# Mixer A's probabilities of two heads turned by VectorE in blocks, by way of a scratch in memory

## The chip, the cores and the metric

The kernel runs on one core of a Trainium2 chip: five engines with queues of their own (TensorE, VectorE, ScalarE, GpSimd, SyncE), on-chip memory of 128 partitions, a set of accumulator banks that TensorE writes, and 16 DMA engines that move data from and to the chip's large memory. The metric is the device time of one execution in microseconds (us).

## The reference

One layer of an encoder over 512 tokens of width 1024, float32. Two attention mixers work side by side on one projection of the normalised input; the change is in mixer A.

```python
def reference(x, norm1_g, w_in, b_gates, q_norm_g, k_norm_g, w_o_a, w_o_b, w_out,
              norm2_g, w_router, w_gate, w_up, w_down, normf_g):
    splits = np.cumsum([A_Q_W, A_KV_W, A_KV_W, B_W, B_W, B_W, D_MODEL])
    for l in range(DEPTH):
        h = rms_norm(x, norm1_g[l])
        z = jnp.einsum('bsd,dn->bsn', h, w_in[l])
        qa, ka, va, qb, kb, vb, ga, gb = jnp.split(z, splits, axis=-1)
        gate_a = jax.nn.sigmoid(ga + b_gates[l, :D_MODEL])
        gate_b = jax.nn.sigmoid(gb + b_gates[l, D_MODEL:])
        ya = jnp.einsum('bsc,cd->bsd', axial_gqa_attention(qa, ka, va, q_norm_g[l], k_norm_g[l]), w_o_a[l])
        yb = jnp.einsum('bsc,cd->bsd', dilated_window_attention(qb, kb, vb), w_o_b[l])
        x = x + jnp.einsum('bsc,cd->bsd', gate_a * ya + gate_b * yb, w_out[l])
        x = x + expert_choice_swiglu(rms_norm(x, norm2_g[l]), w_router[l], w_gate[l], w_up[l], w_down[l])
    return rms_norm(x, normf_g)
```

Mixer A has 8 query heads over 2 key and value heads of width 64. For each head it takes `softmax(q k^T) v` over all 512 tokens:

```python
        s = jnp.einsum('bqkgd,bskd->bkgqs', qb, k).astype(jnp.float32)
        p = jax.nn.softmax(s, axis=-1).astype(v.dtype)
        return jnp.einsum('bkgqs,bskd->bqkgd', p, v)
```

Mixer B has 12 heads in three dilated groups, and takes the distance of two tokens from the score. The experts are 16 gated units with 201 MB of weights.

## The kernel before

Each engine's queue is written out by hand; engines wait on each other by counting semaphores, and the order within a queue is fixed. The stages are: the norm and the projections by token; mixer A; mixer B; the gates and the output projections; the router; the experts in pairs, whose weights stream in through a ring of places; the last norm. float32 products are made of three products of rounded high and low parts, so every weight strip of 128 columns is loaded by SyncE into a ring of four homes (`w_raw`), rounded by ScalarE (`split_hi`) and subtracted by VectorE (`split_lo`). SyncE loads strip n when VectorE has split the strip that was in its home before (`wait_split`).

Mixer A is a loop over 32 units u, four token tiles c of each of 8 heads (`head, c = divmod(u, NT)`). The engines run it as a staggered pipeline.

TensorE, step u: scores of unit u+2 (two matmuls, three score banks in turn, so it waits for the exponential of unit u-1); at u = 9, 17 and 25 the product with the values of the pair of heads that is complete (`values_a`, 16 matmuls); some matmuls of the projection of mixer B (`fill` after the plan `A_FILL`); four transposes of the probabilities of unit u (`turn_probs`) into one of two banks. The last pair's values come in mixer B's first steps.

VectorE, step u: the row maximum of unit u's scores; for unit u-1 the reciprocal of the row sum and the multiplication of the probabilities with it (`norm_probs`); then halves of the projection of mixer B (`low_col`), weight splits (`A_LOWS`), the low half of a finished output (`low_o`, steps `O_LOW`).

ScalarE, step u: the exponential of unit u with its row sum (`soft_exp`); the copy of the turned unit u-2 into `pT` (`read_probs`), which for heads 2 to 7 waits until the values of the pair before are done; high halves of the projection (`high_col`), weight roundings, the high half of a finished output (`read_o`, steps `O_READ`).

`pT` holds two heads, the even one and the odd one, each as 128 keys by 4 key tiles by 512 tokens. `probs_a` are three buffers for the probabilities of a unit. Mixer B's distances (`dist`, 1.5 MB) go into the place of the first heads' queries and are loaded by ScalarE's queue at u = 24. VectorE copies the two far parts of tile 0 to `far` before mixer B begins, since it overwrites the far parts of each tile c with scores and distances added.

```python
            def read_probs(u):
                ...
                act_.wait_ge(probs_turned, u + 1)
                last = act_.activation(pT[:, head % 2, :, cols],
                                       tp[(0, 3)[u % 2]][:, :].rearrange("p (k i) -> p k i", i=P), ACT.Copy)
```

Of the kernel before, what the change touches and what calls it, by code (L numbers as in the profile page):

```python
# [27 lines left out]
ALU = mybir.AluOpType  # L28
# [6 lines left out]
P = 128  # L35
# [21 lines left out]

COL_A = 0
# [26 lines left out]
def encoder_block(nc, x, norm1_g, w_in, b_gates, q_norm_g, k_norm_g, w_o_a, w_o_b, w_out, norm2_g,  # L85
# [39 lines left out]
    pT = sb("pT", [2, NT, SEQ], W0)  # L125
    probs_a = [sb(f"probs_a{i}", [SEQ], W0 + 16 + 2 * i) for i in range(3)]
# [98 lines left out]
    with ExitStack() as ctx:  # L225
# [21 lines left out]
        rope_parts_in = sem("rope_parts_in")  # L247
        gains_in = sem("gains_in")
        x_tile_in = [sem(f"x_tile_in{c}") for c in range(NT)]
        dist_in = sem("dist_in")  # L250
# [27 lines left out]
        probs_turned = sem("probs_turned")  # L278
        pT_done = sem("pT_done")
# [113 lines left out]

        def wait_probs_free(eng, u):

            before = u - 3 if u < NA else max(u - 3, NA - 1)
            if before >= 0:
                eng.wait_ge(probs_turned, before + 1)
# [79 lines left out]
        O_READ, O_LOW = (10, 19, 26), (11, 21, NA)  # L478
# [94 lines left out]
        def _(sp):  # L573
# [201 lines left out]
        def _(act_):  # L775
# [40 lines left out]
            act_.dma_start(rope_in[:, :, :, :], rope).then_inc(rope_parts_in, 16)  # L816
            for dst, src in ((gq, q_norm_g), (gk, k_norm_g)):
                act_.dma_start(dst[:, :], src[0].partition_broadcast(P)).then_inc(rope_parts_in, 16)
# [77 lines left out]
            def read_probs(u):  # L896

                head, c = divmod(u, NT)
                cols = slice(P * c, P * c + P)
                if head >= 2:  # L900

                    act_.wait_ge(pv_done, head // 2)
                act_.wait_ge(probs_turned, u + 1)
                last = act_.activation(pT[:, head % 2, :, cols],  # L904
                                       tp[(0, 3)[u % 2]][:, :].rearrange("p (k i) -> p k i", i=P), ACT.Copy)
                if u >= NA:
                    last = act_.activation(pT_dil[:, head % 2, :, cols],
                                           tp[1][:, 0:2 * P].rearrange("p (g i) -> p g i", i=P), ACT.Copy)
                last.then_inc(pT_done, 1)

            def read_o(i):
                act_.wait_ge(pv_done, i + 1)
                act_.activation(oT_hi[:, i, :], tp[2][:, :], ACT.Copy).then_inc(o_hi_done, 1)
# [254 lines left out]
        def _(pe):  # L1168
# [180 lines left out]
            def turn_probs(u):  # L1349
                pe.wait_ge(probs_normed, u + 1)  # L1350
                if u >= NA:

                    pe.wait_ge(pT_done, u)
# [3 lines left out]
                elif u >= 2:  # L1357
                    pe.wait_ge(pT_done, u - 1)
                for k in range(NT):
                    t = pe.transpose(tp[(0, 3)[u % 2]][:, P * k:P * k + P],  # L1360
                                     probs_of(u)[:, P * k:P * k + P], ident[:, :])
                t.then_inc(probs_turned, 1)

            def values_a(i):

                pe.wait_ge(pT_done, 2 * NT * (i + 1))
                if i:
                    pe.wait_ge(o_lo_done, i)
                kv = 2 * i // (A_HEADS // A_KV)
                for k in range(NT):  # L1370
                    for hh in range(2):
                        mm = pe.matmul(tp[2][HD * hh:HD * hh + HD, :], vA[:, k, HD * kv:HD * kv + HD],  # L1372
                                       pT[:, hh, k, :], start=(k == 0), stop=(k == NT - 1))
                mm.then_inc(pv_done, 1)

            def values_b(hp):
                pe.wait_ge(pT_done, NA + 2 * NT * (hp + 1))
# [21 lines left out]
            for u in range(NA):  # L1399
                if u + 2 < NA:  # L1400
                    scores_a(u + 2)
                if u > 1 and u % (2 * NT) == 1:
                    values_a(u // (2 * NT) - 1)
                fill(A_FILL, u, cols_a, A_LEAD)
                turn_probs(u)
# [457 lines left out]
        def _(dve):  # L1863
# [49 lines left out]
            dve.wait_ge(rope_parts_in, 16 * 3)  # L1913
# [73 lines left out]
            def norm_probs(u, width):  # L1987
                dve.wait_ge(exp_done, u + 1)
                settle(dve.reciprocal(column(rinv, u), column(rsum, u)))
                p = probs_of(u)[:, 0:width]  # L1990
                dve.tensor_scalar(p, p, column(rinv, u), None, ALU.mult).then_inc(probs_normed, 1)

            def low_o(i):
                dve.wait_ge(o_hi_done, i + 1)
                dve.tensor_tensor(oT_lo[:, i, :], tp[2][:, :], oT_hi[:, i, :].bitcast(F32), ALU.subtract)\  # L1995
                    .then_inc(o_lo_done, 1)
# [19 lines left out]
            for u in range(NA + 5):  # L2016
# [19 lines left out]
            dve.wait_ge(dist_in, 16)  # L2036
            settle(dve.tensor_copy(far[:, :], dist[:, 0, SEQ:SEQ + 2 * P]))
            for hp in range(2):
# [6 lines left out]
                for u in range(first, end + 2):  # L2045
# [4 lines left out]
                    if u < end:  # L2050
# [3 lines left out]

                        dve.wait_ge(score_done, NA + 2 * (u - NA) + 1)
                        dve.tensor_tensor(dist[:, c, SEQ:SEQ + 2 * P],
                                          far_two[u % 2][:, 1, :, :].rearrange("p g n -> p (g n)"), far[:, :],
# [399 lines left out]
```

## Time and profile before

| what | value |
|---|---|
| median of 3 runs | 862.2 us (861.8 to 863.08) |
| the profiled execution: its time, its span | 863.15 us, 861.1 us |
| TensorE busy | 839.5 us (97%) |
| VectorE busy | 380.0 us (44%) |
| ScalarE busy | 264.3 us (31%) |
| mean granted clock of TensorE | 0.997 |
| moved by DMA | 239.19 MB, mean 278 GB/s |
| mixer A's loop | about 88 to 163 us of the span |

The span runs from the first to the last instruction of one profiled execution. Names are PE for TensorE, DVE for VectorE, ACT for ScalarE, SP for SyncE. TensorE's matmuls overlap, so their durations add up to more than the time they take; the chain of work gives each the time that it adds. A row's "idle before" is the time in which the engine stood still ahead of it, with what it waited for.

### The profile page before, as it was taken

The page shows a single profiled execution, that of the slowest core. Times are in us where ns is not written, and L with a number is a line of the kernel's source. Part 1 is how long each engine was busy: PE and PEld are TensorE (multiplying, and loading weights), DVE is VectorE, ACT ScalarE, POOL GpSimd, SP SyncE. Part 2 cuts the span into 40 slices and gives each one's busy share as a digit, 9 for nine tenths or more (in the row PEclk, how much of TensorE's full clock was granted, in tenths as well). Part 3 has the DMA queues.
Part 4 walks back from the last instruction along what each step waited for, and adds up shares of the span by engine and source line. Part 5 has one row for each costly group of instructions (what it writes and reads, how often), then busy time and mean ns, then how long its engine had stood idle before and what let it go on. Part 6 is the DMA issues. An engine that isn't in the chain of part 4 may idle for free.

```text
span 861.1 us, 10398 instructions
## 1 busy us (share of the span) xinstructions
PE 839.5 (97%) x4195; PEld 513.0 (60%) x4195; DVE 380.0 (44%) x666; ACT 264.3 (31%) x461; POOL 29.5 (3%) x51
## 2 busy tenths in 40 slices
PE   8999999999999999999999999999999988989996
PEld 7898866687878888888534343344433433334343
DVE  6377987797715254417312237223231321321351
ACT  6333876695624333226011010010100101001231
POOL 1050000000000000003000000000000000000010
PEclk9999999999999999999999999999999999999998
DMA  9730112023035235884899999999999999999996
GB/s 283 181 98 2 49 49 98 25 79 106 19 123 148 79 107 149 311 349 189 326 412 423 429 429 427 427 429 427 429 426 427 427 429 429 425 424 429 425 421 247
DMA packets 81490, 239.19 MB, mean 278 GB/s; under 512 B 8102, under 2 KB 63526, under 8 KB 65828
## 3 DMA queue, kind: packets, MB, share of 16 engines
q1 hardware_dynamic: 76016, 235.94, 69.5%
q10 hardware_dynamic: 5284, 2.09, 1.0%
q8 instruction: 33, 0.54, 0.3%
q0 software_dynamic: 144, 0.51, 0.1%
q14 instruction: 13, 0.11, 0.0%
HBM read 235.92 MB, written 2.62 MB: 277 GB/s over the span
## 4 chain that ended last, share of the span: by engine, by line
PE 88%; DMA 8%; DVE 1%; ACT 1%; issue 1%; POOLq 0%; POOL 0%; SPq 0%; DVEq 0%; ACTq 0%
PE psum L1660 21%; PE psum L1172 11%; PE psum L1692 11%; PE psum L1174 11%; PE psum L1173 11%; DMA wslot<-in_w_down 8%; PE psum L1617 3%; PE psum L1711 3%; PE psum L1360 2%; PE psum L1821 2%; PE psum L1329 2%; PE psum L1372 1%; PE psum L1672 1%; PE psum L1178 1%; PE psum L1625 1%; PE psum L1382 1%
## 5 line engine op out<-in xcount | busy, mean ns | idle before, releaser
L1660 PE MATMUL psum<-wslot,xinT 128*64 128x512 f32 x1000 | 222.1, 595 | 5.2 <-DMA wslot<-in_w_gate 2.4
L1660 PEld LDWEIGHTS psum<-wslot,xinT 128*64 128x64 f32 x1000 | 69.6, 137 | 142.8 <-issue 132.4
L1692 PE MATMUL psum<-wslot,actT 128*64 128x512 f32 x424 | 95.8, 596 | 3.9 <-DMA wslot<-in_w_down 3.9
L1172 PE MATMUL psum<-hT_hi,w_hi 128*128 128x512 f32 x208 | 82.4, 396 | 0.9 <-DVE oT_lo L1995 0.9
L1174 PE MATMUL psum<-hT_hi,w_lo 128*128 128x512 f32 x208 | 81.2, 391 | 0.0
L1173 PE MATMUL psum<-hT_lo,w_hi 128*128 128x512 f32 x208 | 81.1, 390 | 0.0
L1896 DVE TENSOR_TENSOR w_lo<-w_raw,w_hi 128x1024 fp32r<-128x1024 f32 (+1 forms) x46 | 52.9, 1174 | 44.6 <-ACT w_hi L808 44.4
L1692 PEld LDWEIGHTS psum<-wslot,actT 128*64 128x64 f32 x424 | 29.4, 137 | 59.8 <-issue 56.8
L1104 ACT ACTIVATE actT<-psum 128x512 f32<-128x512 f32 x16 | 9.6, 598 | 172.3 <-PE psum L1672 172.3
L2309 DVE TENSOR_TENSOR x<-x,psum 128x512 f32<-128x512 f32 x48 | 29.8, 683 | 58.7 <-PE psum L1711 58.6
L2299 DVE TENSOR_TENSOR y_lo<-psum,y_hi 64x512 fp32r<-64x512 f32 x28 | 19.3, 689 | 79.8 <-ACT y_hi L1114 79.3
L808 ACT ACTIVATE w_hi<-w_raw 128x1024 fp32r<-128x1024 f32 (+1 forms) x46 | 45.2, 1017 | 16.3 <-PE psum L1174 16.3
L1172 PEld LDWEIGHTS psum<-hT_hi,w_hi 128*128 128x128 f32 x208 | 39.0, 188 | 12.0 <-issue 2.8
L1174 PEld LDWEIGHTS psum<-hT_hi,w_lo 128*128 128x128 f32 x208 | 39.1, 188 | 8.5
L1173 PEld LDWEIGHTS psum<-hT_lo,w_hi 128*128 128x128 f32 x208 | 39.1, 188 | 7.9
L1099 ACT ACTIVATE act<-psum,slot_vals 128x512 f32<-128x512 f32 x16 | 11.0, 687 | 93.2 <-PE psum L1660 93.2
L2286 DVE SCALAR_TENSOR_TENSOR act<-psum,slot_vals,act 128x512 f32<-128x512 f32 x16 | 12.0, 750 | 59.1 <-ACT act L1099 59.0
L904 ACT ACTIVATE pT<-psum 128x512 f32<-128x512 f32 x48 | 28.5, 596 | 19.6 <-PE psum L1360 10.1
L1114 ACT ACTIVATE y_hi<-psum 64x512 fp32r<-64x512 f32 x28 | 16.5, 590 | 57.3 <-PE psum L1692 57.0
L1617 PE MATMUL psum<-xn,pick 128*128 128x512 f32 x120 | 29.4, 397 | 0.0
L2252 DVE TENSOR_TENSOR xinT<-psum,small 128x512 f32<-128x512 f32 x15 | 9.7, 687 | 40.0 <-PE psum L1625 40.0
L2292 DVE SCALAR_TENSOR_TENSOR act<-act,slot_fac,psum 128x512 f32<-128x512 f32 x16 | 12.0, 748 | 30.8 <-PE psum L1660 30.8
(287 smaller groups left out, 1307.2 us busy)
## 6 DMA issues: line engine op xcount, KB each, us to landing
wslot<-in_w_up SPq DMA_DIRECT2D x24, 2048.0 KB, 26.0
wslot<-in_w_gate SPq DMA_DIRECT2D x24, 2048.0 KB, 25.0
wslot<-in_w_down SPq DMA_DIRECT2D x22, 2048.0 KB, 23.7
w_raw<-in_w_in SPq DMA_DIRECT2D x34, 512.0 KB, 4.6
wslot<-in_w_up SPq DMA_DIRECT2D x15, 1024.0 KB, 11.2
wslot<-in_w_down SPq DMA_DIRECT2D x15, 1024.0 KB, 27.6
wslot<-in_w_gate SPq DMA_DIRECT2D x14, 1024.0 KB, 11.8
w_raw<-in_w_out SPq DMA_DIRECT2D x8, 512.0 KB, 4.9
```

Source lines behind the costliest of these rows:

```text
L808: act_.activation(hi, raw, ACT.Copy).then_inc(w_hi_done, 1)
L904: last = act_.activation(pT[:, head % 2, :, cols], tp[(0, 3)[u % 2]][:, :].rearrange("p (k i) -> p k i", i=P), ACT.Copy)
L1172: pe.matmul(out_, s_hi, m_hi, start=(k == 0), stop=False)
L1173: pe.matmul(out_, s_hi, m_lo, start=False, stop=False)
L1174: return pe.matmul(out_, s_lo, m_hi, start=False, stop=(k == n_k - 1))
L1617: mm = pe.matmul(bank[6 + f][:, :], pick[:, c, :, :], part[:, c, cols], start=(c == 0 and part is xn_hi), stop=(c == NT - 1 and part is xn ...
L1660: mm = pe.matmul(bank[2 * e + n][CAP * f:CAP * f + CAP, :], xinT[:, HALF * h + k, CAP * e:CAP * e + CAP], wslot[place_of(m)][:, k % PART, ...
L1692: mm = pe.matmul(bank[4 + e][CAP * f:CAP * f + CAP, :], actT[:, e, k, CAP * h:CAP * h + CAP], wslot[place_of(m)][:, k % PART, SEQ * f:SEQ ...
L1711: mm = pe.matmul(bank[added_bank(c, f)][:, :], give[:, p % 2, P * c:P * c + P], part[:, SEQ * f:SEQ * f + SEQ], start=(part is y_hi), stop ...
L1896: dve.tensor_tensor(lo, raw, hi.bitcast(F32), ALU.subtract).then_inc(w_split, 1)
L2299: dve.tensor_tensor(y_lo[rows, cols], bank[4 + e][CAP * f:CAP * f + CAP, :], y_hi[rows, cols].bitcast(F32), ALU.subtract).then_inc(y_lo_do ...
L2309: dve.tensor_tensor(part, part, bank[added_bank(c, f)][:, :], ALU.add).then_inc(added, 1)
```

## The change

Heads 2 and 4 of mixer A (`BLOCK_HEADS`) are no longer turned by TensorE. For their units VectorE takes only the reciprocal; ScalarE multiplies the probabilities with it (`scale_probs`, behind the exponential of the next unit); VectorE transposes the 16 blocks of 32 by 32 of the unit into a buffer `blocks` (`turn_blocks`, two steps behind). When four units of a head are there, SyncE writes `blocks` to a scratch in memory, waits for the write to land, and reads it back into `pT` in four parts of 32 partitions each, so that the rows of one key block come together (`move_blocks`). This stands in SyncE's queue ahead of the loads of strips 21 and 23; the load of the distances moves from ScalarE's queue to SyncE's, behind the second move.

`pT` of all heads of mixer A has its tokens in blocks now (q, c, s in place of c, q, s), so the copies into it and out of the product with the values reorder runs of 32. The values of heads 2 and 3 come at step 19 in place of 17, those of heads 4 and 5 at 26 in place of 25, and wait for the moves; `read_o` and `low_o` go with them. The copy to `far` comes at mixer B's second unit; the first three units read the far parts of the last tile in its place.

```diff
+            def move_blocks(n):
+                h = BLOCK_HEADS[n]
+                sp.wait_ge(blocks_turned, NT * (n + 1))
+                if n:
+                    wait_blocks_in(sp, n - 1)
+                sp.dma_start(turned_rows[n], blocks[:, :, :, :].rearrange("p q k s -> p (q k s)")).then_inc(blocks_moved, 16)
+                wait_blocks_out(sp, n)
+                if h >= 2:
+                    sp.wait_ge(pv_done, h // 2)
+                rows = turned_rows[n].rearrange("(q s) (g n) -> g s q n", q=NT, g=NT)
+                for kq in range(NT):
+                    sp.dma_start(block_rows(SQ * kq, SQ * kq + SQ), rows[kq]).then_inc(blocks_moved, 16)
...
             for n in range(len(strips)):
+                if n in MOVES_BEHIND:
+                    move_blocks(MOVES_BEHIND.index(n))
+                if n == 23:
+                    sp.wait_ge(score_done, 3 * NA // 4)
+                    sp.dma_start(dist[:, :, :], distance).then_inc(shape_parts_in, 16)
                 load_strip(n)
...
-        O_READ, O_LOW = (10, 19, 26), (11, 21, NA)
+        MOVES_BEHIND = (21, 23)
+        VALUES_AT = (9, 19, 26)
+        O_READ, O_LOW = (10, 20, 27), (11, 21, NA)
...
+            def scale_probs(u):
+                act_.wait_ge(probs_normed, u + 1)
+                p = probs_of(u)[:, 0:SEQ]
+                act_.activation(p, p, ACT.Copy, scale=column(rinv, u)).then_inc(probs_scaled, 1)
...
                     soft_exp(u, SEQ, pp[u % 3][:, :])
-                    if u == 3 * NA // 4:
-                        act_.dma_start(dist[:, :, :], distance).then_inc(dist_in, 16)
-                if 2 <= u < NA + 2:
+                if u and in_blocks(u - 1):
+                    scale_probs(u - 1)
+                if 2 <= u < NA + 2 and not in_blocks(u - 2):
                     read_probs(u - 2)
...
             def turn_probs(u):
+                if in_blocks(u):
+                    return
                 pe.wait_ge(probs_normed, u + 1)
...
             def values_a(i):
-                pe.wait_ge(pT_done, 2 * NT * (i + 1))
+                pe.wait_ge(pT_done, whole_before(2 * NT * (i + 1)))
+                if 2 * i in BLOCK_HEADS:
+                    wait_blocks_in(pe, BLOCK_HEADS.index(2 * i))
...
+                        rows = block_rows(0, P)[:, :, P * k:P * k + P] if 2 * i + hh in BLOCK_HEADS else pT[:, hh, k, :]
...
             def norm_probs(u, width):
                 dve.wait_ge(exp_done, u + 1)
+                if in_blocks(u):
+                    dve.reciprocal(column(rinv, u), column(rsum, u)).then_inc(probs_normed, 1)
+                    return
...
+            def turn_blocks(u):
+                head, c = divmod(u, NT)
+                if c == 0 and BLOCK_HEADS.index(head):
+                    wait_blocks_out(dve, BLOCK_HEADS.index(head) - 1)
+                dve.wait_ge(probs_scaled, blocks_before(u + 1))
+                dve.transpose(blocks[:, :, :, SQ * c:SQ * c + SQ].rearrange("p q k s -> p k q s"),
+                              probs_of(u)[:, 0:SEQ].rearrange("p (k q s) -> p k q s", k=NT, q=NT)).then_inc(blocks_turned, 1)
...
                 if 1 <= u <= NA:
                     norm_probs(u - 1, SEQ)
+                if u >= 2 and in_blocks(u - 2):
+                    turn_blocks(u - 2)
...
-            dve.wait_ge(dist_in, 16)
-            settle(dve.tensor_copy(far[:, :], dist[:, 0, SEQ:SEQ + 2 * P]))
+            dve.wait_ge(shape_parts_in, 16 * 4)
...
+                        if u == NA + 1:
+                            settle(dve.tensor_copy(far[:, :], dist[:, NT - 1, SEQ:SEQ + 2 * P]))
```

## Rows read from the trace of the kernel before

**Rows 1.** The page, busy time, share of the span and instructions.

```profile
PE 839.5 (97%) x4195; PEld 513.0 (60%) x4195; DVE 380.0 (44%) x666; ACT 264.3 (31%) x461; POOL 29.5 (3%) x51
```

**Rows 2.** The page, 40 slices of 21.5 us: tenths, and GB/s moved.

```profile
PE   8999999999999999999999999999999988989996
...
DMA  9730112023035235884899999999999999999996
GB/s 283 181 98 2 49 49 98 25 79 106 19 123 148 79 107 149 311 349 189 326 412 423 429 429 427 427 429 427 429 426 427 427 429 429 425 424 429 425 421 247
```

**Rows 3.** The chain, whole span, the longest piece: start us, us, what.

```profile
742.44 33.21 DMA wslot<-in_w_down
```

**Rows 4.** Windows: us, busy us of PE, PEld, DVE, ACT, POOL; clock, DMA, GB/s.

```profile
97.00:107.00 10.00, 10.00 (x58) 7.94 (x55) 9.68 (x20) 8.14 (x19) 0.00 (x0) 1.00 0.37 107
...
117.00:127.00 10.00, 10.00 (x57) 8.28 (x55) 9.13 (x20) 8.83 (x20) 0.00 (x0) 1.00 0.17 49
```

**Rows 5.** The chain in mixer A, 85 to 182 us: start us, us, what.

```profile
115.14 0.44 PE psum L1360 x4
115.57 0.47 PE psum L1329 x2
...
116.28 0.23 PE psum L1173
...
127.70 3.58 PE psum L1372 x16
131.28 0.43 PE psum L1172
...
134.89 0.47 PE psum L1329 x2
...
152.93 0.47 PE psum L1329 x2
...
165.84 0.30 DVE far L2037
```

**Rows 6.** ScalarE's timeline: start us, us, line, operation.

```profile
117.48 0.59 ACT L904 ACTIVATE pT<-psum 128x512 f32<-128x512 f32 x1
...
167.62 0.94 ACT L892 ACTIVATE probs_b<-probs_b,small 128x768 f32<-128x768 f32 x1 [2.62 <-DVE small L2062]
...
855.33 0.61 ACT L1163 ACTIVATE rows<-rows,small 128x384 f32<-128x384 f32 x1 [0.97 <-POOL small L765]
```

**Rows 7.** VectorE's timeline: start us, us, line, operation, [idle before <-releaser].

```profile
116.08 0.69 DVE L2019 TENSOR_REDUCE small<-psum 128x1 f32<-128x512 f32 x1 [1.01 <-PE psum L1329]
116.69 0.15 DVE L1989 RECIPROCAL small<-small 128x1 f32<-128x1 f32 x1
116.87 0.49 DVE L1991 TENSOR_SCALAR probs_a<-probs_a,small 128x512 f32<-128x512 f32 x1
...
122.76 1.22 DVE L1896 TENSOR_TENSOR w_lo<-w_raw,w_hi 128x1024 fp32r<-128x1024 f32 x1
...
126.99 0.68 DVE L2011 TENSOR_TENSOR kB<-psum,kB 64x512 fp32r<-64x512 f32 x1 [0.26 <-ACT kB L927]
...
133.19 0.69 DVE L2011 TENSOR_TENSOR kB<-psum,kB 64x512 fp32r<-64x512 f32 x1 [3.62 <-ACT kB L927]
```

**Rows 8.** DMA issues, whole span: KB each, median us to landing.

```profile
w_raw<-in_w_o_a SPq DMA_DIRECT2D x8, 256.0 KB, 2.8
...
out<-x SPq DMA_DIRECT2D x1, 2048.0 KB, 15.6
dist<-in_distance ACTq DMA_DIRECT2D x1, 1536.0 KB, 6.5
```

**Rows 9.** Line 632, the expert loads of 1024 KB: us from issue to landing.

```profile
DMA to landing us min/median/max: 5.0/11.5/34.2
```

**Rows 10.** Line 599, strip loads between 120 and 150 us: issue ns, starts, landing.

```profile
L599 SPq DMA_DIRECT2D w_raw<-in_w_in x3: 368/368/368, 124.0 to 149.9; - x3
...
DMA to landing us min/median/max: 3.8/3.8/3.9
```

More of the change, by code:

```diff
@@ L56 @@
 KIB = 1024
+SQ = 32
+BLOCK_HEADS = (2, 4)
 COL_A = 0
@@ L125, in encoder_block @@
     pT = sb("pT", [2, NT, SEQ], W0)
+    blocks = sb("blocks", [NT, NT, P], 96)
+    turned_rows = [nc.dram_tensor(f"turned_rows{h}", (P, NT * SEQ), F32, kind="Internal").ap() for h in BLOCK_HEADS]
     probs_a = [sb(f"probs_a{i}", [SEQ], W0 + 16 + 2 * i) for i in range(3)]
@@ L278, in encoder_block @@
         probs_turned = sem("probs_turned")
+        probs_scaled = sem("probs_scaled")
+        blocks_turned = sem("blocks_turned")
+        blocks_moved = sem("blocks_moved")
         pT_done = sem("pT_done")
@@ L392, in probs_of, with in_blocks, whole_before, blocks_before @@
             return (probs_a if u < NA else probs_b)[u % 3]
+        def in_blocks(u):
+            return u < NA and u // NT in BLOCK_HEADS
+        def whole_before(u):
+            return sum(not in_blocks(v) for v in range(u))
+        def blocks_before(u):
+            return u - whole_before(u)
+        def wait_blocks_out(eng, n):
+            eng.wait_ge(blocks_moved, 16 * (1 + NT) * n + 16)
+        def wait_blocks_in(eng, n):
+            eng.wait_ge(blocks_moved, 16 * (1 + NT) * (n + 1))
         def wait_probs_free(eng, u):
             before = u - 3 if u < NA else max(u - 3, NA - 1)
-            if before >= 0:
-                eng.wait_ge(probs_turned, before + 1)
+            if before >= 0 and in_blocks(before):
+                eng.wait_ge(blocks_turned, blocks_before(before + 1))
+            elif before >= 0:
+                eng.wait_ge(probs_turned, whole_before(before + 1))
+        def turned_bank(u):
+            return tp[(0, 3)[whole_before(u) % 2]]
+        def block_rows(first, end):
+            return pT[first:end, 0, :, :].rearrange("p k n -> p (k n)").rearrange("p (q n) -> p q n", q=NT)
+        def token_order(i, rows):
+            if i >= OA:
+                return rows
+            return rows.rearrange("p (q c s) -> p c q s", q=NT, c=NT)
+        def by_tiles(i, rows):
+            if i >= OA:
+                return rows
+            return rows.rearrange("p (c q s) -> p c q s", q=NT, c=NT)
         def column(of, u):
@@ L815, in _ @@
             square_x(2)
-            act_.dma_start(rope_in[:, :, :, :], rope).then_inc(rope_parts_in, 16)
+            act_.dma_start(rope_in[:, :, :, :], rope).then_inc(shape_parts_in, 16)
             for dst, src in ((gq, q_norm_g), (gk, k_norm_g)):
-                act_.dma_start(dst[:, :], src[0].partition_broadcast(P)).then_inc(rope_parts_in, 16)
+                act_.dma_start(dst[:, :], src[0].partition_broadcast(P)).then_inc(shape_parts_in, 16)
             square_x(3)
@@ L902, in read_probs @@
                     act_.wait_ge(pv_done, head // 2)
-                act_.wait_ge(probs_turned, u + 1)
-                last = act_.activation(pT[:, head % 2, :, cols],
-                                       tp[(0, 3)[u % 2]][:, :].rearrange("p (k i) -> p k i", i=P), ACT.Copy)
+                act_.wait_ge(probs_turned, whole_before(u + 1))
+                if head < A_HEADS:
+                    dst = pT[:, head % 2, :, :].rearrange("p k (q c s) -> p k q c s", q=NT, c=NT)[:, :, :, c, :]
+                    src = turned_bank(u)[:, :].rearrange("p (k q s) -> p k q s", k=NT, q=NT)
+                else:
+                    dst = pT[:, head % 2, :, cols]
+                    src = turned_bank(u)[:, :].rearrange("p (k i) -> p k i", i=P)
+                last = act_.activation(dst, src, ACT.Copy)
                 if u >= NA:
@@ L1349, in turn_probs @@
             def turn_probs(u):
+                if in_blocks(u):
+                    return
                 pe.wait_ge(probs_normed, u + 1)
                 if u >= NA:
-                    pe.wait_ge(pT_done, u)
+                    pe.wait_ge(pT_done, whole_before(u))
                     for g in range(2):
@@ L1356, in turn_probs @@
                                      probs_of(u)[:, SEQ + P * g:SEQ + P * g + P], ident[:, :])
-                elif u >= 2:
-                    pe.wait_ge(pT_done, u - 1)
+                elif whole_before(u) >= 2:
+                    pe.wait_ge(pT_done, whole_before(u) - 1)
                 for k in range(NT):
-                    t = pe.transpose(tp[(0, 3)[u % 2]][:, P * k:P * k + P],
+                    t = pe.transpose(turned_bank(u)[:, P * k:P * k + P],
                                      probs_of(u)[:, P * k:P * k + P], ident[:, :])
@@ L1371, in values_a @@
                     for hh in range(2):
+                        rows = block_rows(0, P)[:, :, P * k:P * k + P] if 2 * i + hh in BLOCK_HEADS else pT[:, hh, k, :]
                         mm = pe.matmul(tp[2][HD * hh:HD * hh + HD, :], vA[:, k, HD * kv:HD * kv + HD],
-                                       pT[:, hh, k, :], start=(k == 0), stop=(k == NT - 1))
+                                       rows, start=(k == 0), stop=(k == NT - 1))
                 mm.then_inc(pv_done, 1)
             def values_b(hp):
-                pe.wait_ge(pT_done, NA + 2 * NT * (hp + 1))
+                pe.wait_ge(pT_done, whole_before(NA + 2 * NT * (hp + 1)))
                 pe.wait_ge(o_lo_done, OA + hp)
@@ L1401, in _ @@
                     scores_a(u + 2)
-                if u > 1 and u % (2 * NT) == 1:
-                    values_a(u // (2 * NT) - 1)
+                if u in VALUES_AT:
+                    values_a(VALUES_AT.index(u))
                 fill(A_FILL, u, cols_a, A_LEAD)
@@ L1910, in _ @@
                 split_lo(n)
-            dve.wait_ge(rope_parts_in, 16 * 3)
+            dve.wait_ge(shape_parts_in, 16 * 3)
             for n, g in enumerate((gq, gk)):
@@ L2051, in _ @@
                         head, c = divmod(u - NA, NT)
+                        if u == NA + 1:
+                            settle(dve.tensor_copy(far[:, :], dist[:, NT - 1, SEQ:SEQ + 2 * P]))
                         dve.wait_ge(score_done, NA + 2 * (u - NA) + 1)
                         dve.tensor_tensor(dist[:, c, SEQ:SEQ + 2 * P],
-                                          far_two[u % 2][:, 1, :, :].rearrange("p g n -> p (g n)"), far[:, :],
+                                          far_two[u % 2][:, 1, :, :].rearrange("p g n -> p (g n)"),
+                                          dist[:, NT - 1, SEQ:SEQ + 2 * P] if u < NA + NT - 1 else far[:, :],
                                           ALU.add).then_inc(far_added, 1)
```

9 lines of the change are left out of this document (4 added, 5 removed).

## Prediction

> **What bounds the kernel now.** I read the page first. TensorE is busy 97% of the span [rows 1], but the slices tell two stories: up to about 400 us TensorE is at 9 and the DMA is mostly idle, from about 430 us both are at 9 and the DMA moves some 427 GB/s [rows 2]. The long chain pieces late in the span are weight transfers [rows 3]. So the end is set by the expert weights' stream; but that stream can begin only when TensorE's earlier work gives up memory, so whatever shortens TensorE before 400 us moves the stream, and the end, by as much. I take that as 1:1 and make its failure a rival.
>
> The change touches mixer A: 32 units (head times tile) between 88 and 163 us. In stretches of it TensorE is busy all the time, VectorE up to 9.7 of 10 us and ScalarE up to 8.8 [rows 4]. The chain there is nothing but TensorE: four transposes 0.44 us, two score matmuls 0.47, three or six fill matmuls of 0.23, and each product with the values 3.58, followed by a first fill matmul of 0.43 instead of 0.23 [rows 5]. A microsecond taken from TensorE here is a microsecond gained, as long as VectorE and ScalarE, nearly full themselves, keep up. So I check three clocks: TensorE's, VectorE's and that of the two round trips through memory.
>
> **What TensorE loses.** Heads 2 and 4 are units 8 to 11 and 16 to 19: 32 transposes, 8 x 0.44 = 3.52 us [rows 5]. The copy to `far`, 0.30 us, stands on the chain just ahead of mixer B [rows 5]; it moves behind the first unit's work. There it delays VectorE by 0.30 when TensorE is 0.30 earlier, so I book the gain of 0.30 and no cost. Gross gain 3.82 us. The matmuls that read the rows in blocks take the same columns: no change. The reordered writes and reads of whole heads move the same 512 elements in runs of 32: nothing, with any slowdown of `read_probs` going against ScalarE's slack.
>
> **What ScalarE and VectorE get.** ScalarE loses eight reads of 0.59 and gets eight scalings from memory to memory; the 768 wide exponential takes 0.94, the 384 wide scaling 0.61 [rows 6], so about 0.72: +0.13 each, +1.0 in all. VectorE loses eight multiplications (0.49, of which 0.50 with the gap) and gets eight block transposes, which no row shows. Bounds: not under 0.49, the fastest pass over 512 elements here; not over the 1.22 of a 1024 element pass [rows 7]. Nearest is a plain one-input pass over 512, 0.69, so +0.2 each, +1.6 in all. ScalarE no longer issues the load of the distances.
>
> **VectorE's clock.** With TensorE earlier by three units' transposes (1.32), the scores of unit 13 end at 116.04 - 1.32 = 114.72 [rows 5]. VectorE then does reduce 0.61 (start to start), reciprocal 0.19, multiply for unit 12 0.50 [rows 7], and the transpose of unit 11, 0.69: done at 116.75. From there to the transpose of unit 19 its list is: two q halves 1.40; units 14, 15, 16 at 1.32 each; two weight splits at 1.14; five steps of reduce and reciprocal 0.80 (17 to 21), one multiply 0.50, four transposes 2.76, four passes for k at 0.70. Together 1.40 + 3.96 + 2.28 + 4.00 + 0.50 + 2.76 + 2.80 = 17.7, and about 1.9 us of waiting: in the trace of before the k passes already wait on ScalarE's copies (0.26 and 3.62 us, the latter behind the values that now come later) [rows 7], and ScalarE now has a scaling ahead of those copies, 0.72, twice, and the split. So unit 19 is turned at about 136.4.
>
> TensorE meets this at unit 20, the first whole unit behind. Undisturbed, it reaches the values of heads 2 and 3, now behind the scores of unit 21, at 135.36 - 3.78 (the values that stood ahead, with the slower matmul) - 7 x 0.44 = 128.5 [rows 5], and unit 20's transposes at 128.5 + 3.58 + 0.90 + 0.47 + 1.39 = 134.85. VectorE has unit 20's probabilities at 136.4 - 0.69 = 135.7, and unit 21's some 0.3 later than TensorE wants them. A lag of about 1.2 us, which is not made up, since TensorE has no idle time behind.
>
> **The round trips.** SyncE writes 1 MB, waits, and issues four reads of 256 KB, each into 32 partitions. SyncE is free: the loads of strips 21 to 23 came at 124.0 to 149.9, an issue of 0.37 each [rows 10], and each waits for a split on VectorE. Strip 21 now stands behind the first move, strip 23 and the distances behind the second; they are wanted in mixer B, tens of microseconds later, and the distances (6.5 us) land by about 155 for a use at 163.
>
> The first window is from 116.75 to 128.5: 11.75 us. The second is from 136.4 to TensorE's values of heads 4 and 5 behind the scores of unit 28: 153.40 - 3.78 - 3.52 + 1.2 = 147.3, so 10.9 us. Behind a late trip stand TensorE's whole queue, and at the second ScalarE's read of unit 24, which needs the same values done, and with it the exponential of unit 27.
>
> No row shows a write and read back. Nearest rows: 256 KB land in 2.8 us and 1536 KB in 6.5 [rows 8], 512 KB in 3.8 [rows 10], 1024 KB in 5.0 at the least [rows 9]. Lower end: 5.0 for the write, 3 x 0.37 of issuing and 2.8 for the last read, 0.2 for two hand-overs: 9.1. Upper end: half of the 15.6 us of the 2048 KB output [rows 8], which queues behind weights, is 7.8, with four reads one after the other, 11.2, and 0.2: 19.2. I take the write like a load, 5.0, the reads like one load of 1024 KB after three issues, 6.1, and 0.2: 11.3, near the low end because no other transfer of size is under way then. The first window covers it, the second not by 0.4.
>
> All these transfers go to 128 partitions [rows 8, 9]; none shows what 32 cost. The Trainium skill, page "SBUF — State Buffer", section "Door 1: The DMA port swizzle (why `[64,N]` ≈ `[32,N]`)", speaks against the change: 32 partitions reach half of the 16 ports, and 64 no more. By its figures 1 MB in four such reads is moved at half of 435 GB/s, an estimate of 4.8 us of data; this would make the trip some 12 us and the sum a gain of about 1.4.
>
> **The sum.** 3.82 - 1.2 - 0.4 = 2.2 us. The profiled execution took 863.15, of which 861.1 are span and 2.05 lie around it; it would become 860.95. It stands 0.95 above the median of the runs, 862.2, from which I predict 860.0. A measurement of this kernel tells about 0.2%, 1.7 us, from no change.
>
> **The rivals.** In each, the first lag is the larger of 1.2 and the trip less 11.75; what the first adds to 1.2 also widens the second window.
>
> The narrow reads run at half rate. From rows: 256 KB more cost (5.0 - 2.8)/3 = 0.73, the fixed part is 2.07; at half rate the reads take 2.07 + 4 x 1.47 = 7.9, the trip 13.1, lags 1.35 and 2.05: gain 0.4, no change, 862. The Trainium skill's rule above is this one. For it: every read goes to a quarter of the partitions. Against: three issues overlap data.
>
> The round trip is the new bound (the other side). Behind 12.95 the second lag stays at 2.05 and the first grows with the trip; it decides at 11.75 + 3.82 - 2.05 = 13.5, where the gain is gone. With a write of 5.0 and four reads in series, 16.4 in all, the lags are 4.65 and 2.05: 2.9 us slower, 865.1. For it: a write to memory and its completion are shown nowhere but in the output's 15.6. Against: the DMA is idle around.
>
> VectorE's transpose costs 1.22. The lag grows by some four transposes, 4 x 0.53 = 2.1, and the second window moves along: gain 0.1, 862.1. For it: VectorE at 9.13 of 10 between 117 and 127 [rows 4]; against: one element per pass step is what its other one-input passes do.
>
> The stream sets the end alone. Then nothing of A's time reaches the end: 862.2, no change. For it: the saturated DMA; against: its share falls to 4 in the slice at 390 us, where it waits for TensorE's chain [rows 2].
>
> VectorE and ScalarE keep up better than my list: lag 0 to 0.5 with a trip under 10.9, gain 3.3 to 3.8, 858.4 to 858.9.
>
> **How the numbers follow.** Forecast, trip to 11.7 with a lag near 1.2, gain 1.8 to 2.6: 0.34. Keeps up better: 0.10. Half rate or a trip up to 14: 0.21. Round trip as bound, beyond that: 0.17. Slow transpose: 0.10, half of it behind 863.9 if the trip is long too. Stream: 0.08. Faster by over 0.2% takes the first two, 0.44. Same takes half rate, stream, and part of the slow transpose, and the shortest of the long trips: 0.33. Slower takes the rest: 0.23. The range: down to 858.6, short of the best case's end; up to 864.4, the trip of 15.7 us, which leaves out about one in ten at either side. Without the slower cases it would be 859.2 to 861.0.
>
> **What would show it.** Right: no transposes on TensorE for units 8 to 11 and 16 to 19; a VectorE transpose of about 0.69; the write landing in 5 and the last read 6 after its first issue; TensorE's pause before the values of heads 2 and 3 near zero, before units 20 and 21 about 1.2 in all, before the values of heads 4 and 5 about 0.4; the start of mixer B and the first expert load earlier by the same 2.2. Wrong: a pause of several microseconds before either product; a transpose at 1.2; or mixer B earlier and the end not. The weakest terms are the trip, then VectorE's waiting, which I could only bound by what ScalarE has to do first.

## The result and the profile after

The changed kernel took 864.01 us in the median of 20 executions (862.68 to 867.25), the kernel before 862.23 (861.72 to 863.71): a ratio of 1.0022, 95% interval 1.0015 to 1.0028. It is slower by 1.8 us where 2.2 us less were forecast. The single times lie 4.6 us apart, those of before 2.0. The profiled execution was the fastest of them, 862.68 us with a span of 860.6, so its trace shows the change at its best.

The page of the changed kernel, busy time and slices, answers [rows 1, 2]:

```profile
PE 836.9 (97%) x4163; PEld 508.8 (59%) x4163; DVE 381.2 (44%) x666; ACT 264.3 (31%) x461; POOL 29.5 (3%) x51
...
PE   8999999999999999999999999999999998989996
...
DMA  9830156123034335884899999999999999999996
```

TensorE has 32 instructions less and the moves show as DMA in the slices from 107 to 150 us. What went wrong is inside mixer A. Its windows (us, busy us of PE, PEld, DVE, ACT, POOL; clock, DMA, GB/s), to be held against [rows 4]:

```profile
107.00:117.00 10.00, 9.32 (x42) 5.47 (x41) 7.26 (x16) 7.58 (x16) 0.00 (x0) 1.00 0.19 54
117.00:127.00 10.00, 10.00 (x53) 8.11 (x52) 9.09 (x19) 7.68 (x18) 0.00 (x0) 1.00 0.68 199
...
137.00:147.00 10.00, 9.72 (x53) 7.67 (x52) 8.96 (x20) 7.87 (x18) 0.00 (x0) 1.00 0.79 233
147.00:157.00 10.00, 8.97 (x43) 5.02 (x42) 5.18 (x10) 4.66 (x11) 0.00 (x0) 1.00 0.59 205
```

TensorE is no longer busy throughout: it stands for 0.7, 0.3 and 1.0 us in three of these windows. In the last one VectorE and ScalarE are half idle too; the kernel before has in the same window:

```profile
147.00:157.00 10.00, 10.00 (x51) 6.22 (x50) 7.48 (x15) 6.22 (x14) 0.00 (x0) 1.00 0.44 159
```

All three engines wait there for something else. TensorE's timeline of the changed kernel says where (start us, us, line, operation, [idle before <-releaser]; L1440 are the transposes of one unit, L1455 a product with the values):

```profile
91.29 0.60 PE L1440 MATMUL psum<-ident,probs_a 128*128 128x128 f32 x4
...
108.24 3.65 PE L1455 MATMUL psum<-pT,vA 128*64 128x512 f32 x16 [0.68 <-ACT pT L978]
...
118.09 0.60 PE L1440 MATMUL psum<-ident,probs_a 128*128 128x128 f32 x4
...
129.48 3.65 PE L1455 MATMUL psum<-pT,vA 128*64 128x512 f32 x16
...
135.79 0.66 PE L1440 MATMUL psum<-ident,probs_a 128*128 128x128 f32 x4
...
142.56 0.66 PE L1440 MATMUL psum<-ident,probs_a 128*128 128x128 f32 x4 [0.28 <-DVE probs_a L2077]
...
144.21 0.60 PE L1440 MATMUL psum<-ident,probs_a 128*128 128x128 f32 x4
...
148.59 3.65 PE L1455 MATMUL psum<-pT,vA 128*64 128x512 f32 x16 [1.02 <-issue]
...
153.03 0.63 PE L1440 MATMUL psum<-ident,probs_a 128*128 128x128 f32 x4
...
157.75 0.66 PE L1440 MATMUL psum<-ident,probs_a 128*128 128x128 f32 x4 [0.66 <-DVE probs_a L2077]
...
161.03 0.66 PE L1440 MATMUL psum<-ident,probs_a 128*128 128x128 f32 x4 [0.77 <-DVE probs_a L2077]
...
162.91 1.04 PE L1440 MATMUL psum<-ident,probs_a 128*128 128x128 f32 x8
```

The same units in TensorE's timeline of the kernel before:

```profile
90.90 0.60 PE L1360 MATMUL psum<-ident,probs_a 128*128 128x128 f32 x4
...
118.86 0.60 PE L1360 MATMUL psum<-ident,probs_a 128*128 128x128 f32 x4
...
138.42 0.65 PE L1360 MATMUL psum<-ident,probs_a 128*128 128x128 f32 x4
...
146.24 0.60 PE L1360 MATMUL psum<-ident,probs_a 128*128 128x128 f32 x4
...
153.93 0.60 PE L1360 MATMUL psum<-ident,probs_a 128*128 128x128 f32 x4
...
162.13 1.04 PE L1360 MATMUL psum<-ident,probs_a 128*128 128x128 f32 x8
```

The first and the last row of each are units 0 and 30; between them stand units 12, 20, 24 and 26, and in the changed kernel also units 23, 28 and 29, the three that wait for VectorE. Counted from unit 0 (0.39 us later in the changed kernel), TensorE is ahead by 1.16 us at unit 12, 3.02 at unit 20, 2.42 at unit 24, 1.29 at unit 26, and at unit 30 it is 0.39 behind. The gain was there, and was given back in four places: 0.68 us ahead of the first product with the values; 0.60 between units 20 and 24, of which a wait for VectorE at unit 23 shows as 0.28 and the rest is spread over the steps; 1.13 between units 24 and 26, almost all of it the pause ahead of the values of heads 4 and 5; and 1.68 behind them, where VectorE delivers units 28 and 29 late (0.66 and 0.77 of it are waits).

The last loss begins on ScalarE. Its timeline, the changed kernel:

```profile
106.99 0.71 ACT L988 ACTIVATE probs_a<-probs_a,small 128x512 f32<-128x512 f32 x1
107.60 0.58 ACT L978 ACTIVATE pT<-psum 128x512 f32<-128x512 f32 x1
...
152.28 0.60 ACT L978 ACTIVATE pT<-psum 128x512 f32<-128x512 f32 x1 [6.75 <-PE psum L1455]
152.77 0.68 ACT L960 ACTIVATE probs_a<-psum,small 128x512 f32<-128x512 f32 x1
```

The row at 152.28 is `read_probs` of unit 24. It may not write into `pT` until the product that reads head 4's rows there is done, so ScalarE stands for 6.75 us, and the exponential of unit 27 (152.77) behind it. The same two operations in the kernel before:

```profile
150.93 0.60 ACT L904 ACTIVATE pT<-psum 128x512 f32<-128x512 f32 x1 [3.37 <-PE psum L1372]
...
151.90 0.69 ACT L892 ACTIVATE probs_a<-psum,small 128x512 f32<-128x512 f32 x1
```

VectorE's timeline of the changed kernel shows the wait for that exponential, 3.84 us, and the price of a block transpose:

```profile
107.90 0.69 DVE L2086 STREAM_TRANSPOSE blocks<-probs_a 128x512 f32<-128x512 f32 x1
...
153.58 0.16 DVE L2075 RECIPROCAL small<-small 128x1 f32<-128x1 f32 x1 [3.84 <-ACT probs_a L960]
```

The first two rows of ScalarE in the changed kernel explain the 0.68: the scaling of unit 8 goes ahead of the read of unit 7, for which the first product waits.

SyncE's queue of the changed kernel shows the two trips:

```profile
117.72 0.34 SPq L700 DMA_DIRECT2D turned_rows<-blocks  x1
121.63 1.76 SPq L707 DMA_DIRECT2D pT<-turned_rows  x4
...
136.38 0.34 SPq L700 DMA_DIRECT2D turned_rows<-blocks  x1
141.17 1.75 SPq L707 DMA_DIRECT2D pT<-turned_rows  x4
142.96 0.43 SPq L715 DMA_DIRECT2D dist<-in_distance  x1
```

The first write landed in 3.9 us, the second in 4.8; from the second trip's start to the product that waits for it are 148.59 - 136.38 = 12.2 us.

### The profile page after: what moved, and what is told of

Same layout as the page of the kernel before. It is cut to its first block, busy times and chain, and to the rows that moved or that the text cites. A ratio compares the mean times of both kernels' runs of the same rounds, so it can differ in the third digit from the quotient of the medians.

```text
span 860.6 us, 10333 instructions
## 1 busy us (share of the span) xinstructions
PE 836.9 (97%) x4163; PEld 508.8 (59%) x4163; DVE 381.2 (44%) x666; ACT 264.3 (31%) x461; POOL 29.5 (3%) x51
## 4 chain that ended last, share of the span: by engine, by line
PE 82%; DMA 8%; DVE 6%; ACT 2%; issue 1%; POOLq 0%; POOL 0%; ACTq 0%; DVEq 0%; SPq 0%
PE psum L1743 21%; PE psum L1775 11%; PE psum L1250 10%; PE psum L1252 10%; PE psum L1251 10%; DMA wslot<-in_w_down 7%; PE psum L1700 3%; PE psum L1794 3%; PE psum L1904 2%; DVE small L2115 2%; PE psum L1440 1%; PE psum L1256 1%; PE psum L1755 1%; PE psum L1708 1%; DVE probs_a L2077 1%
## 5 line engine op out<-in xcount | busy, mean ns | idle before, releaser
L978 ACT ACTIVATE pT<-psum 128x512 f32<-128x512 f32 x40 | 23.7, 594 | 15.6 <-PE psum L1440 8.9
```

The source lines that it names most:

```text
L978: last = act_.activation(dst, src, ACT.Copy)
```

## The experiments

All start from the changed kernel. "Shift" is unit 30's start on TensorE, counted from unit 0, against the kernel before (71.23 us there), from one trace each.

| kernel | median us | before, same chip | ratio (95%) | shift us |
|---|---|---|---|---|
| changed, again | 864.2 | 862.64 | 1.002 (1.001 to 1.003) | +1.19 |
| no trip | 861.92 | 862.64 | 0.999 (0.9981 to 0.9999) | -0.68 |
| late read | 863.33 | 862.64 | 1.0009 (0.9999 to 1.0019) | +0.69 |
| distances late | 863.85 | 862.64 | 1.0022 (1.0011 to 1.0033) | +1.09 |
| own place | 861.9 | 862.34 | 0.9999 (0.999 to 1.0008) | -1.38 |
| strip 22 behind | 863.69 | 862.34 | 1.0013 (1.0002 to 1.0023) | +1.07 |
| ports apart | 863.42 | 862.34 | 1.0015 (1.0006 to 1.0024) | +0.95 |
| read 7 first | 863.18 | 862.34 | 1.0017 (1.0006 to 1.0028) | +0.47 |
| own place, step 28 | 861.0 | 862.36 | 0.9984 (0.9975 to 0.9993) | -1.50 |
| the same, read 7 first | 860.17 | 862.36 | 0.9979 (0.997 to 0.9988) | -2.05 |
| head 4 alone | 864.2 | 862.36 | 1.0017 (1.0008 to 1.0026) | +1.43 |

Shift and time go together in every row, within what one trace can say of a median: what mixer A gains or loses on TensorE reaches the end. A single row places the time no closer than some 2 us: the traced executions' times less unit 30's start are 699.8 to 701.7 us. "Own place", whose shift and median agree least, was traced in its fastest execution (860.77).

**The changed kernel again.**

> The changed kernel itself, for a second trace and for the spread of its times. First theory (ScalarE is held by the read of unit 24 until the values of heads 4 and 5 are done, and its backlog then delays units 28 and 29): median near 864.0, and the trace again shows TensorE waiting for VectorE at units 28 and 29, some 1.5 us in all. Second theory (the length of the round trips, which differs from execution to execution, is the loss): near 864.0 with single times between 862.7 and 867, and the pause ahead of the values of heads 4 and 5 differs from the 1.0 us of the first trace by about as much as the time does.

Its trace has the same waits at units 28 and 29, 1.7 us in all. The pause ahead of the values of heads 4 and 5 is 1.80 us in place of 1.02, with a second write of 5.5 us; the profiled time is 1.6 us above the first trace's. The pause is 0.78 longer, half of that difference; the other half lies outside of mixer A. Both theories hold a part.

**No trip.**

```diff
-                if n in MOVES_BEHIND:
-                    move_blocks(MOVES_BEHIND.index(n))
...
-                if 2 * i in BLOCK_HEADS:
-                    wait_blocks_in(pe, BLOCK_HEADS.index(2 * i))
```

> SyncE's write and reads of the scratch and all waits for them are left out, so the values of heads 2 and 4 come from what lies in that place; VectorE's, ScalarE's and TensorE's work and its order stay. First theory: the pause of 1.0 us ahead of the values goes, the backlog of ScalarE behind them stays (1.5 to 1.7 us at units 28 and 29), so about 861.5 to 862.5. Second theory: all of the loss goes, about 860.0 to 860.7, and the single times lie as close together as those of the kernel before (within 2 us).

861.92, 2.3 us under the changed kernel and only 0.7 under the kernel before; the single times lie within 1.5 us. So the trips, and the differences between executions, cost some 2 us, and about 3 of the 3.8 us are lost without them. TensorE's timeline, units 28, 29 and the following with no trip:

```profile
156.38 0.66 PE L1438 MATMUL psum<-ident,probs_a 128*128 128x128 f32 x4 [0.66 <-DVE probs_a L2073]
...
159.65 0.66 PE L1438 MATMUL psum<-ident,probs_a 128*128 128x128 f32 x4 [0.77 <-DVE probs_a L2073]
```

The two waits are the same 0.66 and 0.77 as with the trip: ScalarE's hold needs no late trip, only the values at step 26.

**Late read.** ScalarE reads unit 24 behind the exponential of unit 27.

```diff
-                if 2 <= u < NA + 2 and not in_blocks(u - 2):
+                if 2 <= u < NA + 2 and not in_blocks(u - 2) and u != 26:
+                    if u == 27:
+                        read_probs(u - 3)
                     read_probs(u - 2)
```

> ScalarE reads unit 24 behind the exponential of unit 27 and not ahead of it; nothing else changes. First theory: ScalarE does the exponential and a half of the projection while it waits, TensorE waits less for VectorE at units 28 and 29, 0.7 to 1.5 us gained against the changed kernel, 862.5 to 863.3. Second theory: no change, 864.0.

863.33, 0.9 us better, in a trace whose pause was 1.96 us. The intervals of the two ratios overlap, so the time alone doesn't decide; in the trace the wait at unit 28 is gone and that at unit 29 stays, 0.76. In favour of the first theory, at the lower end of its price.

**Distances late.** SyncE waits for the reads of head 4 ahead of loading the distances.

```diff
                 if n == 23:
+                    wait_blocks_in(sp, len(BLOCK_HEADS) - 1)
```

> SyncE loads the distances only when the reads of head 4 have landed. Second theory: the four reads share the DMA engines with the 1.5 MB behind them (the last landed in 6.2 us against 5.0 at head 2), so the second trip is shorter by about 1 us and the time 863.0. First theory: the pause ahead of the values shrinks by the same 1 us, ScalarE's backlog stays, 863.0 to 863.5. If the reads don't share, no change from 864.0.

863.85, and a pause of 1.75 us. From the first read's issue to the product are 148.84 - 141.48 = 7.4 us, as in the changed kernel: the reads were not slowed by what stood behind them. Both expectations of 1 us were wrong, and so was what they set out from: in the changed kernel's trace the last read landed in 6.2 us at head 2 and in 6.0 at head 4, and 5.0 is the median of the four at either.

**Own place.** Head 4's rows are read back into the buffer of the blocks, which is free once they are written out, and ScalarE's read of unit 24 waits for the values of heads 2 and 3 only. (SyncE's wait for those values ahead of head 4's reads goes with it; in the changed kernel they were done at 133 us, ahead of the second write.)

```diff
+            rows = pT[first:end, 0, :, :].rearrange("p k n -> p (k n)") if h == 2 else \
+                blocks[first:end, :, :, :].rearrange("p q k s -> p (q k s)")
+            return rows.rearrange("p (q n) -> p q n", q=NT)
...
-                    act_.wait_ge(pv_done, head // 2)
+                    act_.wait_ge(pv_done, 2 if head == 6 else head // 2)
```

> The rows of head 4 are read back into the buffer of the blocks, which is free by then, and not into the first half of pT; so ScalarE's read of unit 24 no longer waits for the values of heads 4 and 5. First theory (ScalarE's backlog behind those values costs 1.7 us at units 28 and 29, with the trip or without): TensorE's waits for VectorE at units 28 and 29 go, 1.5 to 1.7 us gained against the changed kernel, about 862.4, while the pause ahead of the values stays at 1 to 2 us. Second theory (the trip alone): no change, 864.0.

861.9, 2.1 us under the changed kernel's median, with the trip as long as it was (12.4 us from the write's issue to the product). TensorE's waits for VectorE behind the values are gone; the waits list of this kernel between 85 and 166 us keeps, of waits of more than 0.5 us on TensorE itself (PE; us in all, times, longest):

```profile
PE psum L1457 <- issue: 1.2, 1, 1.2
PE psum L1457 <- ACT pT L980: 0.7, 1, 0.7
```

The first is the pause for the trip, the second the wait of the first product. This settles the largest loss.

**Strip 22 behind.** The second move goes ahead of strip 22's load.

```diff
-        MOVES_BEHIND = (21, 23)
+        MOVES_BEHIND = (21, 22)
```

> The second move stands ahead of the load of strip 22 in SyncE's queue and not behind it. If the 512 KB of strip 22, issued 1.3 us ahead of the second write, are what makes that write land in 4.8 to 5.6 us where the first took 3.9, the second write takes 3.9 to 4.2 and the pause ahead of the values of heads 4 and 5 shrinks by 0.9 to 1.6 us: 862.5 to 863.1. If the write's length is the memory's own, it stays near 5 and the time at 864.0.

863.69; the second write still took 5.2 us. Strip 22 is not what makes it longer than the first. (Nor is it that it comes second: with head 4 alone, below, the only write, at the same place, took 5.0.)

**Ports apart.**

```diff
-                for kq in range(NT):
+                for kq in (0, 2, 1, 3):
```

> The four reads are issued in the order of key blocks 0, 2, 1, 3 in place of 0, 1, 2, 3, so that the lower and the upper half of the partitions take turns. If reads into one half of the partitions run at half rate (215 to 233 GB/s moved while the reads of head 2 were under way, against 412 under the write), neighbouring reads overlap better and the last lands about 1 us sooner, the pause ahead of the values of heads 4 and 5 shrinks by as much: 863.0 to 863.5. If the rate is bound otherwise, no change from 864.0.

863.42, a pause of 1.57 us. The DMA still moved 205 to 262 GB/s under the reads: no such gain as expected, and the difference in time is within the spread.

**Read 7 first.**

```diff
-                if u and in_blocks(u - 1):
+                if u and in_blocks(u - 1) and u != 9:
                     scale_probs(u - 1)
                 if 2 <= u < NA + 2 and not in_blocks(u - 2):
                     read_probs(u - 2)
+                if u == 9:
+                    scale_probs(u - 1)
```

> At step 9 ScalarE reads unit 7 ahead of scaling unit 8, and not behind it. The wait of 0.68 us ahead of the first product with the values goes. If nothing later takes it up, 0.6 us gained against the changed kernel, 863.4; if VectorE's list up to unit 19 sets the later times, the start of the second move stays where it is and so does the end, 863.8 to 864.0.

The wait ahead of the first product is gone (the product starts at 107.18 with no idle time), and units 12 to 25, counted from unit 0, come 0.6 us earlier; so does the second write. Unit 26 doesn't: the pause ahead of the values of heads 4 and 5 is 1.72 us here, against 1.02 in the changed kernel's first trace. The time is 863.18, with an interval that overlaps the changed kernel's.

**Own place, values at step 28.**

```diff
-        VALUES_AT = (9, 19, 26)
-        O_READ, O_LOW = (10, 20, 27), (11, 21, NA)
+        VALUES_AT = (9, 19, 28)
+        O_READ, O_LOW = (10, 20, 29), (11, 21, NA)
```

> Head 4's rows have their own place, as in the run before, and the values of heads 4 and 5 come at step 28 in place of 26, so the second trip has some 4 us more. If what is left of the loss is the pause ahead of these values (1.0 us in that run's trace, and more where the trip is longer), the pause goes, and with it the spread of the single times: 860.5 to 861.3, all within 2 us. If the trip costs in another way (its traffic, SyncE's queue), no change from 861.9.

861.0, and the single times lie within 1.9 us (860.18 to 862.04), where those of "own place" lie 3.5 apart. The pause is gone and the spread with it.

**The same with read 7 first.**

> The same, and at step 9 ScalarE reads unit 7 ahead of scaling unit 8. With no pause behind it to swallow it, the 0.6 us of the first product's wait are gained too: 860.0 to 860.7, below both kernels. If VectorE's list sets the times behind unit 20, about the same as without: 860.8.

860.17 (859.33 to 861.74), 0.2% under the kernel before and the fastest of all. TensorE's timeline of this kernel, the first product, unit 26, unit 27 with the first matmul of the product behind, and unit 30:

```profile
107.18 3.65 PE L1459 MATMUL psum<-pT,vA 128*64 128x512 f32 x16
...
148.18 0.66 PE L1444 MATMUL psum<-ident,probs_a 128*128 128x128 f32 x4 [0.94 <-DVE probs_a L2081]
...
150.53 0.60 PE L1444 MATMUL psum<-ident,probs_a 128*128 128x128 f32 x4
...
151.53 0.64 PE L1459 MATMUL psum<-pT,vA 128*64 128x512 f32 x1
...
160.01 1.04 PE L1444 MATMUL psum<-ident,probs_a 128*128 128x128 f32 x8
```

What is left of the loss is VectorE: with neither the trip nor ScalarE in the way TensorE waits 0.94 us for it at unit 26, ahead of which VectorE has two halves of the projection and a weight split of 1.23 us to do.

**Head 4 alone.**

```diff
-BLOCK_HEADS = (2, 4)
+BLOCK_HEADS = (4,)
...
-        MOVES_BEHIND = (21, 23)
-        VALUES_AT = (9, 19, 26)
-        O_READ, O_LOW = (10, 20, 27), (11, 21, NA)
+        MOVES_BEHIND = (23,)
+        VALUES_AT = (9, 17, 26)
+        O_READ, O_LOW = (10, 19, 27), (11, 21, NA)
```

> Head 4 alone is turned in blocks, into pT as in the changed kernel; head 2 is turned by TensorE, and the values of heads 2 and 3 are back at step 17, those of heads 4 and 5 stay at 26. TensorE loses 1.76 us of transposes and 0.3 for the copy to far; the wait of 0.68 ahead of the first product is not there. First theory: ScalarE's hold by the read of unit 24 stays, and the second window is shorter by what head 2 no longer gives, so the loss of 1.5 to 1.7 us at units 28 and 29 and a pause of some 1 to 2 us remain: 863.0 to 864.5, no better than the kernel before. Second theory (two trips cost, one costs half): about 862.5.

864.2, as slow as both heads together. Its trace has the pause (1.39 us) and the waits at units 28 and 29 (0.65 and 0.76): head 4 alone is enough for the loss, while TensorE is rid of half of the transposes only. Head 2 alone was not run. The single times lie within 1.3 us (863.25 to 864.56), although the trip isn't covered: a pause for the trip does not by itself spread them.

## Why the prediction was wrong

The time lies inside the range given (858.6 to 864.4), and that is luck: its upper end stood for a trip of 15.7 us, and the trip took 12.2 to 13.1. Most of the loss came from elsewhere.

**TensorE sets the pace, and mixer A reaches the end: right.** The shift column shows it over 3.5 us of differences, and the rival of a stream that sets the end alone fell. The first expert load, which the prediction named as a sign, is issued at 245.6 us before, 246.3 in the changed kernel and 243.4 in the fastest kernel.

**What TensorE loses: right.** By unit 20 it was 3.02 us ahead, with all eight units' transposes gone (3.52) and one unforeseen wait of 0.68 behind it.

**The prices of the new operations: right.** A block transpose took 0.70 us (0.69 forecast), a scaling 0.71 (0.72). The rival of a slow transpose fell.

**The cost of ScalarE's new order: the step that failed.** The prediction names the chain, "at the second ScalarE's read of unit 24, which needs the same values done, and with it the exponential of unit 27", and gives it no price: the sum 3.82 - 1.2 - 0.4 has no term for it. It cost 1.68 us in the trace of the changed kernel. Nor does it need a late trip, as that sentence has it: without any trip the same two waits are there. In the kernel before the values come at step 25, a step ahead of that read; there ScalarE is held too, but is free some 3 us ahead of unit 26's transposes (150.93 and 153.93 in its trace), in the changed kernel 0.75 us ahead (152.28 and 153.03). As I read the two timelines, one step later for the product is one whole step less for ScalarE's backlog of an exponential, a read and two halves of the projection. That the hold is the cause is shown by the run: giving head 4's rows a place of their own removed it, both waits, and 2.1 us of time.

**ScalarE's extra time: missed in one place.** The eight scalings were set against slack as a sum, +1.0 us. The first one stands ahead of the read for which the first product waits: 0.68 us, again without a term in the sum. With the pause behind it out of the way, turning the two about was worth 861.0 - 860.17 = 0.8 us by the medians, whose intervals overlap, and 0.55 by the shift.

**The round trips: the mechanism right, the size wrong.** The forecast had 11.3 us against a window of 10.9, a pause of 0.4. The second trip took 12.2 us and the pause was 1.02; in the traces of the other kernels with the values at step 26 the pause was 1.2 to 2.0. The first window held, as forecast, but only just: head 2's last read, issued at 123.0, landed 6.2 us later, and the product began at 129.48. The term that was too small is the reads (6.1 forecast); the write, booked at 5.0, took 4.8 in this trace and up to 5.6 in others. While the first head's reads were under way, the DMA moved this much (40 slices of 0.375 us from 116 us on):

```profile
GB/s 0 0 0 0 0 0 197 459 393 350 350 502 502 44 0 0 0 38 147 147 142 295 306 229 235 224 218 218 220 217 216 199 188 240 292 236 158 26 44 0
```

First the write, 350 to 502 GB/s, then the reads with strip 21 behind them, mostly 188 to 240. Half of the rate was one of the rivals; with it the prediction's own term gives 7.9 us for the reads, and from their first issue to the product were 148.59 - 141.17 = 7.4. That rival by itself still left a gain of 0.4. The Trainium skill, page "SBUF — State Buffer", section "Door 1: The DMA port swizzle (why `[64,N]` ≈ `[32,N]`)", has 32 partitions reach half of the ports; the 188 to 240 GB/s agree with it. That taking turns between the halves changed little is neither for nor against it, since the order of the packets isn't seen.

**VectorE's lag: too large, and elsewhere.** 1.2 us were forecast ahead of units 20 and 21, where TensorE waits for nothing; 0.60 were lost between units 20 and 24, 0.28 of it in a wait at unit 23.

**The copy to `far`: booked too high.** Mixer B's first fill starts at 170.61 in the changed kernel and 170.15 before, where unit 30 was 0.78 later: 0.32 gained. Three units on (176.84 and 176.14) the difference is 0.70 again: VectorE, with the copy in its loop now (0.28 us at 170.47), gives most of it back.

The sum by what was measured, for the profiled execution: 3.52 from the transposes, less 0.68, 0.60, 1.13 and 1.68, is a loss of 0.57, where the trace has 0.39. The other executions lose more: the time without the trips lies 2.3 us below the median, while the pause of the first trace was 1.0.

The long executions, 865 to 867 us, were not caught in a trace, and what makes them long stays open. For long trips speaks that the spread goes when the trips are left out and when head 4's is covered. But with head 4 alone its trip isn't covered and the times lie within 1.3 us. And of the ten executions above 865 us in the two sets of the changed kernel seven show a mean granted clock of 0.995 or 0.996, of the 22 others two; the rest have 0.997 to 0.999. TensorE's clock may carry a part of the length, and no run tells it from the trip's. Why the second write took 4.8 to 5.6 us and the first 3.9 stays open too.

## What to carry to other kernels

Moving an operation one step later in a fixed order moves everything that is queued behind whoever waits for its end; price that engine's backlog against the time to its next deadline, even if the operation itself comes without a wait. A buffer that is shared only by chance is worth a second look: the blocks' own buffer was free, and using it was worth 2.1 us, covering the trip after that 0.9. Where the cover of a trip through memory is about as long as the trip, leave it more: with the rows in a place of their own, a window of some 4 us more took away the pause and the spread.

## What the hardware showed

Reads from memory into 32 partitions each moved mostly 188 to 240 GB/s with four of them queued, where a write of the same megabyte from all 128 partitions moved 350 to 502. The reads went in packets of 2 KB and the write in packets of 8 KB (of the 1761 packets in that window 512 are of the one size and 128 of the other); packets of that size needn't be that slow, since a strip's load in packets of 512 bytes, into 128 partitions, moved 306 to 346 GB/s between 138.8 and 140.0 us in the kernel before. The write from on-chip memory to the chip's large memory landed in 3.9 us at head 2 and in 4.8 to 5.6 at head 4; the fastest load of 1024 KB took 5.0 [rows 9].
